# Last block's final norm: reciprocal root on ScalarE, half of the weight multiplied in beforehand, stores on two queues

### Which function is being tuned?

```python
def rms_norm(x, g):
    xf = x.astype(jnp.float32)
    y = xf * lax.rsqrt(jnp.mean(xf * xf, axis=-1, keepdims=True) + RMS_EPS)
    return (y * g.astype(jnp.float32)).astype(x.dtype)

def swiglu(x, w_gate, w_up, w_down):
    return (jax.nn.silu(x @ w_gate) * (x @ w_up)) @ w_down
...
    for l in range(DEPTH):                                   # DEPTH = 1
        u = rms_norm(h, norm_mix_g[l]) @ w_in[l]
        ...                                                  # conv group and gated linear attention
        h = h + jnp.concatenate([y_conv, y_gla], axis=-1) @ w_out[l]
        h = h + swiglu(rms_norm(h, norm_ffn_g[l]), w_ffn_gate[l], w_ffn_up[l], w_ffn_down[l])
    y = rms_norm(h, norm_final_g)
    return y[:, N_META:]
```

### What does the change do?

In the last block alone: the mean of squares of the first half plus epsilon is formed early on VectorE; the first half of h is multiplied by the norm weight early, too. Behind each tile's second half, ScalarE computes exp(-0.5 ln(mean)) with the early sum as its bias. VectorE multiplies the second half by root and weight, ScalarE the first half by the root. The first half is stored through ScalarE's DMA queue, the second through SyncE's.

```diff
@@ tail(t), in the loop over u of t == 0
                             P.add("act", lambda e, u=u, i=i: e.activation(out=xn_tm[i][:, 0:512], in_=h[hs][u][:, 0:512], func=AF.Square,
                                                                           accum_out=stn[:, u, 5:6]),
                                   R=[Bh[hs][u]], W=[Bxn[i], Bst[u]])
+                            P.add("dve", lambda e, u=u: e.tensor_scalar(out=stn[:, u, 4:5], in0=stn[:, u, 5:6], scalar1=1.0 / D,
+                                                                        scalar2=RMS_EPS, op0=ALU.mult, op1=ALU.add),
+                                  R=[Bst[u]], W=[Bst[u]])
+                            P.add("dve", lambda e, u=u: e.tensor_tensor(out=h[hs][u][:, 0:512], in0=h[hs][u][:, 0:512],
+                                                                        in1=gfin[:, 0:512], op=ALU.mult),
+                                  R=[Bh[hs][u], Bgain[id(gfin)]], W=[Bh[hs][u]])
...
                     P.add("act", lambda e: e.activation(out=xn_tm[i][:, 0:512], in_=hh_, func=AF.Square, accum_out=stt[:, 0:1]),
                           R=[Bht], W=[Bxn[i], Bst[t]])
-                    P.add("dve", lambda e: e.tensor_tensor(out=stt[:, 0:1], in0=stt[:, 0:1], in1=stt[:, 5:6], op=ALU.add),
+                    y = stt[:, 1:2]
+                    P.add("act", lambda e: e.activation(out=y, in_=stt[:, 0:1], func=AF.Ln, scale=1.0 / D, bias=stt[:, 4:5]),
                           R=[Bst[t]], W=[Bst[t]])
-                    y = rsq_col(stt, Bst[t], 1.0 / D, RMS_EPS)
-                    for cb in range(2):
+                    P.add("act", lambda e: e.activation(out=y, in_=y, func=AF.Exp, scale=-0.5), R=[Bst[t]], W=[Bst[t]])
+                    Bo = [Buf("o"), Buf("o")]
+                    Bfin.extend(Bo)
+                    P.add("dve", lambda e: e.scalar_tensor_tensor(out=hh_, in0=hh_, scalar=y, in1=gfin[:, 512:1024],
+                                                                  op0=ALU.mult, op1=ALU.mult),
+                          R=[Bht, Bst[t], Bgain[id(gfin)]], W=[Bo[1]])
+                    P.add("act", lambda e: e.activation(out=ht[:, 0:512], in_=ht[:, 0:512], func=AF.Copy, scale=y),
+                          R=[Bht, Bst[t]], W=[Bo[0]])
+                    for cb, eng in ((0, "act"), (1, "sp")):
                         cs = slice(cb * 512, cb * 512 + 512)
-                        Bo = Buf("o")
-                        P.add("dve", lambda e, cs=cs: e.scalar_tensor_tensor(out=ht[:, cs], in0=ht[:, cs], scalar=y, in1=gfin[:, cs],
-                                                                             op0=ALU.mult, op1=ALU.mult),
-                              R=[Bht, Bst[t], Bgain[id(gfin)]], W=[Bo])
-                        Bfin.append(Bo)
-                        P.add("sp", lambda e, cs=cs: e.dma_start(out=out[orow0 + t * 128:orow0 + (t + 1) * 128, cs], in_=ht[:, cs]),
-                              R=[Bo], dkey=f"fin{t}_{cb}")
+                        P.add(eng, lambda e, cs=cs: e.dma_start(out=out[orow0 + t * 128:orow0 + (t + 1) * 128, cs], in_=ht[:, cs]),
+                              R=[Bo[cb]], dkey=f"fin{t}_{cb}")
```

### Where does the old version spend its time?

One profiled execution on the slowest core, in us unless ns is written; L12 is line 12 of the kernel. 1 busy time (PEld: TensorE's weight loads), 2 busy tenths in 40 slices (PEclk: granted clock), 3 DMA queues, 4 the chain that ended last, 5 costly groups with the idle time before them and its releaser, 6 DMA issues.

```text
span 1556.2 us, 26223 instructions; the slowest of 8 cores (1535.7 to 1556.2 us)
## 1 busy us (share of the span) xinstructions
PE 1465.0 (94%) x8107; PEld 688.9 (44%) x8258; DVE 905.8 (58%) x1845; ACT 559.2 (36%) x867; POOL 231.8 (15%) x329
## 2 busy tenths in 40 slices
PE   4959999978999999999999999999999999999997
PEld 2524444434444444444444444444444444444443
DVE  5645355345765576646855558555676567655533
ACT  4447422123432345233452334423353234523111
POOL 2322321110240103101030000300021010300000
PEclk9979999999999999999999999999999999999999
DMA  9986699987756754447543576337654475444652
GB/s 186 257 245 149 152 167 176 196 245 207 193 162 204 252 172 149 149 149 247 168 130 124 187 230 179 110 122 242 198 159 140 146 251 149 149 145 150 214 151 95
DMA packets 79943, 276.08 MB, mean 177 GB/s; under 512 B 10928, under 2 KB 11312, under 8 KB 79808
## 3 DMA queue, kind: packets, MB, share of 16 engines
q1 hardware_dynamic: 55728, 188.79, 38.0%
q0 software_dynamic: 23472, 85.01, 23.3%
q10 hardware_dynamic: 608, 0.60, 0.2%
HBM read 250.50 MB, written 41.94 MB: 188 GB/s over the span
## 4 chain that ended last, share of the span: by engine, by line
PE 80%; DMA 10%; issue 3%; DVE 2%; ACT 2%; SPq 2%; POOL 0%; DVEq 0%; ACTq 0%; POOLq 0%
PE ps L655 54%; PE ps L1318 17%; DMA h<-xin 3%; PE ps L915 3%; DMA wring<-wsc 3%; DMA wring<-wpack 1%; PE ps L646 1%; SPq L817 1%; DMA out<-h 1%; DMA rep<-vT 1%; PE ps L773 1%; DMA wsc<-wring 1%; PE ps L1220 0%; PE ps L943 0%; ACT xT L649 0%
## 5 line engine op out<-in xcount | busy, mean ns | idle before, releaser
L655 PE MATMUL ps<-x2T,wring 128*128 128x512 bf16 x2678 | 613.3, 382 | 22.6 <-DMA wring<-wsc 8.8
L655 PEld LDWEIGHTS ps<-x2T,wring 128*128 128x128 bf16 x2752 | 266.4, 98 | 345.4 <-issue 42.6
L1318 PE MATMUL ps<-wring,actT 128*128 128x512 bf16 x1284 | 293.4, 379 | 3.5 <-DMA wring<-wpack 1.6
L1296 ACT ACTIVATE ftmp<-ps 128x512 f32<-128x512 f32 x176 | 104.5, 595 | 304.0 <-PE ps L655 275.0
L1297 DVE SCALAR_TENSOR_TENSOR ftmp<-ftmp,ps 128x512 f32<-128x512 f32 x176 | 120.0, 685 | 156.9 <-ACT ftmp L1296 153.1
L1318 PEld LDWEIGHTS ps<-wring,actT 128*128 128x128 bf16 x1320 | 127.6, 98 | 150.0 <-issue 2.5
L655 PE MATMUL ps<-xT,wring 128*128 128x512 bf16 x720 | 163.8, 381 | 3.1 <-ACT xT L649 1.6
L1299 DVE SCALAR_TENSOR_TENSOR actT<-ftmp,ps 128x512 bf16<-128x512 f32 x176 | 120.1, 686 | 51.6 <-PE ps L655 48.2
L750 DVE SCALAR_TENSOR_TENSOR rep<-vT,wtap,rep 128x512 f32<-128x512 bf16 x180 | 134.6, 748 | 9.8 <-DVE rep L750 0.5
L655 PE MATMUL ps<-wring,yT 128*128 128x512 bf16 x502 | 115.8, 379 | 0.6
L655 PEld LDWEIGHTS ps<-xT,wring 128*128 128x128 bf16 x736 | 71.9, 98 | 89.6 <-issue 6.0
(11 more groups left out here) (206 smaller groups left out, 1351.6 us busy)
## 6 DMA issues: line engine op xcount, KB each, us to landing
wring<-wsc SPq DMA_DIRECT2D x318, 512.0 KB, 4.6
wring<-wpack POOLq DMA_DIRECT2D x52, 512.0 KB, 8.6
wsc<-wring POOLq DMA_DIRECT2D x38, 512.0 KB, 7.1
out<-h POOLq DMA_DIRECT2D x28, 512.0 KB, 7.3
h<-xin POOLq DMA_DIRECT2D x24, 512.0 KB, 10.8
rep<-vT SPq DMA_DIRECT2D x96, 102.0 KB, 2.2
h<-xin SPq DMA_DIRECT2D x8, 512.0 KB, 13.8
actT<-wpack POOLq DMA_DIRECT2D x6, 512.0 KB, 21.9
```

The lines of the kernel that those rows point to most:

```text
L655: ins = e.matmul(pt_ap, lhsT=lhs(kc), rhs=rhs(kc), start=(kc == 0), stop=(kc == KC - 1))
L1296: P.add("act", lambda e: e.activation(out=th[:], in_=pg[:], func=AF.Tanh, scale=0.5), R=[Bpg], W=[Bth])
L1318: ins = e.matmul(ps[t][:], lhsT=actT[:, j, t * 128:(t + 1) * 128], rhs=wd3[:, j - 4 * s_, :], start=(j == 0), stop=(j == NJ - 1))
```

### How long did it take before?

| | |
|---|---|
| time, median of 3 runs | 1565.23 us (1563.52 to 1587.25) |
| time of the profiled execution | 1557.75 us |
| its span, slowest core | 1556.2 us (cores 1535.7 to 1556.2) |
| TensorE busy | 1465.0 us, 94% |
| VectorE busy | 905.8 us, 58% |
| ScalarE busy | 559.2 us, 36% |
| chain that ended last | TensorE 80%, DMA 10%, issue 3%, VectorE 2%, ScalarE 2% |

### Faster or slower?

About level: a run takes 0.22% less time than it did.

| | before | after |
|---|---|---|
| time, median of 20 runs each | 1565.03 us | 1562.79 us |
| ratio of the comparable runs | | 0.9978 (0.9968 to 0.9988) |
| the same, timed again later | | 0.9987 (0.9972 to 1.0003) |
| profiled execution: span of the slowest core | 1556.2 us | 1559.2 us |
| closing stretch, median of 8 cores | 28.53 us | 26.68 us |

The comparable runs are those in which no half of the chip ran at a lowered clock. The change made the kernel 0.2% faster, 3.4 us by the first ratio (1.9 to 5.0 us). The two profiled spans stand the other way round: the spans of the cores of one execution differ by some 20 us (1535.7 to 1556.2 before), so a gain of this size is not read from two spans.

A forecast was written before the change was run, and what follows sets the result against it. TensorE was taken to bound the kernel almost to its end. Saving 1.4 us on the root and 0.7 on the multiplications, less up to 0.7 for the stores, gave 1.4 to 2.1 us less: 1563.6 us, range 1558.5 to 1567.5.

The forecast's parts named there:

- The time falls by 0.1%: Whole kernel: 1.4 to 2.1 us less, 1563.6 us expected, nearly hidden by the spread of the runs.
- The work on tiles 0 to 2 is done before TensorE delivers the next, so only tile 3 sets the end: Last block's closing norm: only what follows the last matmul of tile 3 counts; work on earlier tiles is hidden.
- The root is there 1.4 us sooner: Tile 3's closing: logarithm and exponential on ScalarE replace seven small VectorE operations, root at about 1550.7 instead of 1552.1 us.
- Multiplications side by side save 0.7 us: Tile 3's closing: the two halves are multiplied together, on VectorE in 0.7 us and ScalarE in 0.6 us.
- Together the stores give back up to 0.7 us: Kernel's end: two 256 KB stores leaving together need about 1.4 us at 385 GB/s, one needs 0.7.
- One table load, in tile 0, off the path: ScalarE in the last block: logarithm and exponential seem to share a table, so one 1.28 us load, none in tile 3.
- the feared alternation of tables in the last tile: Strongest way to end slower: two loads (2.6 us) in the last tile, ScalarE's store queue 1 us late, about 1567.5 us.
- The early multiplications fall where VectorE waits for TensorE: Last block: four early half-tile multiplications on VectorE, 0.7 us each, lie off the path.

### Why was the prediction right, and why one of its steps was not?

**The cause of the gain.** In the last block's closing norm the change shortens the stretch from the end of the first-half down projection to the end of the kernel from 28.53 to 26.68 us, by 1.85 us in the median (28.51 to 28.72 before and 26.51 to 26.73 after over the eight cores). It is the sum of three effects: tile 3's closing, the work behind its last matmul, begins 0.8 us sooner; its root and multiplications take 2.0 us less; its stores take 0.9 us more. The main one is the root on ScalarE: with it alone (both multiplications left on VectorE, both stores on SyncE's queue) the stretch was 26.41 us, 2.1 us less than before: the whole gain and 0.3 us besides. Of the 2.1 us, 0.8 is the earlier start of tile 3's closing and 1.3 its shorter root.

**"The time falls by 0.1%": right.** 1.4 to 2.1 us less was forecast, 1563.6 us; 1562.79 was measured. The timed ratio of 0.9978 says 3.4 us (1.9 to 5.0), timed again 2.0 us (4.4 less to 0.5 more). The 1.85 us of the traces lies just below the first interval and in the middle of the second. All instructions ahead of the closing stretch are the same, in the same order. What may be left beyond 1.85 us isn't traced to anything, and no run shows that it is there.

**"The work on tiles 0 to 2 is done before TensorE delivers the next, so only tile 3 sets the end": wrong.** It was nearly so, but not quite. VectorE's closing of a tile took 4.96 us before: an addition of 0.69, a wait of 0.97 for ScalarE's squares, seven small operations in 2.0, multiplications in 1.42, the last 0.1 of which overlaps the next addition. TensorE's 22 matmuls took 4.75 us. In the trace the next tile's addition starts only behind these multiplications, never in the wait for ScalarE, so that wait lengthens the period, and each tile made VectorE 0.2 to 0.3 us later. With the change in tiles 0 to 2 alone, tile 3 closing as before, the stretch was 27.67 us, 0.86 less; by the prediction it should have stayed at 28.5. With the change in tile 3 alone it was 27.28. The sign had stood in the trace of before: of four additions only the first waited for TensorE at all. VectorE's busy time there, 3.3 of 5 us a tile, hides it.

**"The root is there 1.4 us sooner": right in kind.** It measured 1.28 us; the logarithm took 0.30 instead of the 0.20 that was taken from earlier activations of one column, whose bias is a constant. The Trainium skill, in "ScalarE: Activation LUTs", section "What ACT_TABLE_LOAD costs", says that each per-partition pointer operand adds about 93 ns to an activation. The trace agrees: the earlier logarithms of one column, with a constant bias, took 198 ns, this one, whose bias is a column (one value per partition), 0.30 us.

**"Multiplications side by side save 0.7 us": right.** 1.42 us became 0.75. ScalarE's half took 0.72 us where 0.6 was reckoned, which VectorE's 0.75 covers.

**"Together the stores give back up to 0.7 us": too little.** They gave back 0.9. With both stores on SyncE's queue and all else as in the changed kernel it was 0.6, so the second queue cost 0.3 us where it was reckoned free. The Trainium skill, in "DMA: Bandwidth & Descriptors", section "Issuing engines are not separate DMA queues", says that issuing from several engines saves only the time to initiate a DMA, since the transfers share the same DMA engines. On the transfers the trace agrees: the two stores ran as one burst of 1.4 us at 365 to 403 GB/s, with one queue as with two.

**"One table load, in tile 0, off the path": right.** Of tiles 0 to 3 only tile 0 shows it, so the feared alternation of tables in the last tile did not occur (L1361 is the logarithm and L1363 the exponential of the kernel after):

```profile
1540.23 1.28 ACT L1361 ACT_TABLE_LOAD   x1
1541.53 0.30 ACT L1361 ACTIVATE stn<-stn 128x1 f32<-128x1 f32 x1
1541.92 0.21 ACT L1363 ACTIVATE stn<-stn 128x1 f32<-128x1 f32 x1
```

It came near to the path: tile 1's addition had only 0.29 us to spare, against 1.7 in the later tiles. With the root alone on ScalarE and the multiplications left on VectorE, tile 1's addition came 0.28 us later than that and without a wait, which tile 2 made up.

**"The early multiplications fall where VectorE waits for TensorE": right.** Its wait ahead of tile 0's addition shrank from 3.70 to 0.98 us, and the addition still waited.

**The sum.** With the prediction's own terms at their measured size (1.28 for the root, 0.67 for the multiplications, less 0.92 for the stores) the gain would have been 1.0 us, below the 1.4 to 2.1 forecast. The term that it lacked, 0.8 us of lag, filled the gap. The total was right partly by this coincidence.

### What carries over to other kernels?

For "hidden" work, compare its period per tile with that of the engine it hides behind, waits within the chain included, not its busy time; a repeated instruction that waits for the supposed bottleneck only the first time is the sign that it has fallen behind. At this kernel's end, two halves finished together were not better than one finished early: the multiplications gained 0.7 us by running side by side, and the joint store lost 0.6 on one queue and 0.9 on two. So take the parts one at a time. A gain of 2 us in 1560 was settled here by a stretch that differs by 0.2 us or less over the cores, since the times themselves spread by more.

### What did the runs show that was not expected?

The last two stores cost 0.3 us more at the kernel's end through two queues than through one (3.33 against 3.04 us after the last multiplication), although their packets ended nearly equally late, 2.45 and 2.39 us after it. In the traces most of the difference lies between the last packet and the last completion signal of the two stores: 0.56 us with two queues, 0.36 us with one, and 0.35 us before (medians of the cores). Why the signals come later with two queues was not tested.
